# Two loads of the SSD gate, each as one transfer of 128 rows or as two of 120 and 8 rows

**Profile.** The page is one execution under the profiler, slowest core; times in us unless marked ns, Lnnn a source line. Parts: engine busy times, 40 slices in busy tenths (PEclk is TensorE's granted clock), DMA queues, the critical chain, the costliest instruction groups (busy, mean ns, idle before and its releaser), DMA issues.

```text
span 250.2 us, 3085 instructions; the slowest of 8 cores (245.2 to 250.2 us)
## 1 busy us (share of the span) xinstructions
PE 229.3 (92%) x1234; PEld 130.2 (52%) x1234; DVE 102.2 (41%) x179; ACT 74.4 (30%) x129; POOL 12.8 (5%) x27
## 2 busy tenths in 40 slices
PE   7799999999999999999999999999999998555890
PEld 7776587785573867656754353664332322112330
DVE  0389748699679046770617255212110010010003
ACT  2379344954177226121211064003000000000002
POOL 4005322000000000000000000000000000000000
PEclk9999999999999999999999999999999999999997
DMA  6999999999999999999999999999999999999801
GB/s 115 260 344 341 313 313 318 327 331 346 326 342 344 358 339 343 338 359 326 358 339 296 335 329 350 341 346 344 330 355 337 346 339 348 341 320 345 233 23 42
DMA packets 13278, 78.06 MB, mean 312 GB/s; under 512 B 1968, under 2 KB 2096, under 8 KB 4560
## 3 DMA queue, kind: packets, MB, share of 16 engines
q1 hardware_dynamic: 12144, 76.68, 91.0%
q0 software_dynamic: 752, 0.93, 2.7%
q10 hardware_dynamic: 368, 0.24, 0.3%
HBM read 77.20 MB, written 0.26 MB: 310 GB/s over the span
## 4 chain that ended last, share of the span: by engine, by line
PE 77%; DMA 17%; SPq 2%; DVE 1%; ACT 1%; issue 0%; DVEq 0%
PE ps L496 28%; DMA ring<-wstream 13%; PE ps L517 7%; PE ps L519 7%; PE ps L518 7%; PE ps L862 6%; DMA x_raw<-xw 4%; PE ps L711 3%; PE ps L483 2%; PE ps L484 2%; PE ps L485 2%; SPq L420 2%; PE ps L600 1%; PE ps L700 1%; PE ps L572 1%; PE ps L639 1%
## 5 line engine op out<-in xcount | busy, mean ns | idle before, releaser
L517 PE MATMUL ps<-xh,w_parts 128*128 128x512 f32 x80 | 32.3, 403 | 2.5 <-DVE xl L1177 2.5
L519 PE MATMUL ps<-xh,w_parts 128*128 128x512 f32 x80 | 31.2, 391 | 0.0
L518 PE MATMUL ps<-xl,w_parts 128*128 128x512 f32 x80 | 31.2, 390 | 0.0
L496 PE MATMUL ps<-ring,xn 128*64 128x512 f32 x128 | 29.1, 597 | 0.0
L496 PE MATMUL ps<-ring,h_t 128*64 128x512 f32 x112 | 25.3, 595 | 3.8 <-DMA ring<-wstream 3.8
L862 PE MATMUL ps<-more,hid_t 128*64 128x512 f32 x64 | 22.4, 598 | 3.9 <-DMA ring<-wstream 3.4
L1130 DVE TENSOR_TENSOR w_parts<-ring,w_parts 128x1024 fp32r<-128x1024 f32 x18 | 21.8, 1222 | 9.4 <-ACT w_parts L915 9.3
L1142 DVE SCALAR_TENSOR_TENSOR cacc<-pre,vec,cacc 128x512 f32<-128x512 f32 x30 | 22.5, 751 | 7.2 <-ACT cacc L926 6.5
L862 PE MATMUL ps<-ring,hid_t 128*64 128x512 f32 x64 | 22.1, 597 | 3.0 <-DMA ring<-wstream 3.0
L915 ACT CAST w_parts<-ring 128x1024 fp32r<-128x1024 f32 x18 | 18.7, 1043 | 16.7 <-DMA ring<-wstream 13.1
L1397 DVE TENSOR_SCALAR hid_tok<-ps 128x512 f32<-128x512 f32 x4 | 2.8, 692 | 41.9 <-PE ps L496 41.9
(11 more groups left out here) (254 smaller groups left out, 291.3 us busy)
## 6 DMA issues: line engine op xcount, KB each, us to landing
ring<-wstream SPq DMA_DIRECT2D x54, 1024.0 KB, 25.6
more<-wstream SPq DMA_DIRECT2D x14, 1024.0 KB, 23.1
ring<-wstream SPq DMA_DIRECT2D x4, 512.0 KB, 18.1
x_raw<-xw SPq DMA_DIRECT2D x4, 256.0 KB, 10.0
x_raw<-xw SPq DMA_DIRECT2D x2, 512.0 KB, 10.7
ring<-wstream SPq DMA_DIRECT2D x4, 256.0 KB, 23.2
bias<-relv_sb POOLq DMA_DIRECT2D x8, 48.0 KB, 7.0
poolw_sb<-poolw POOLq DMA_DIRECT2D x1, 256.0 KB, 7.7
```

What stands on the lines that cost most here:

```text
L496: mm = pe.matmul(ps[c * OWN:(c + 1) * OWN, bank, 0:width], x_of(k), slot(load)[:, at:at + width], start=(k == first), stop=(k == last))
L517: pe.matmul(ps[:, acc % 2, :], hi, xh[:, k, :], start=(k == 0), stop=False)
L518: pe.matmul(ps[:, acc % 2, :], hi, xl[:, k, :], start=False, stop=False)
L519: return pe.matmul(ps[:, acc % 2, :], lo, xh[:, k, :], start=False, stop=(k == KT - 1))
```

**Timings so far.**

| | before |
|---|---|
| median of 3 runs | 253.28 us |
| time of the profiled execution | 252.21 us |
| its span, slowest core (7) | 250.2 us |
| spans of cores 0 to 7 | 247.3, 248.5, 245.7, 248.3, 245.2, 248.8, 246.5, 250.2 us |
| PE busy | 229.3 us (92%) |
| DVE busy | 102.2 us (41%) |
| ACT busy | 74.4 us (30%) |
| moved by DMA | 78.06 MB, mean 312 GB/s |
| granted TensorE clock, mean of core 7 | 0.995 |

**Task.**

```python
h = rmsnorm(x, norm1_w)
proj = h @ w_in                       # gates | z | xBC | dt | q, k, v | u
y_ssd = ssd_mixer(z, xbc, dt_raw, ...)
y_att = swa_sink_attention(q, k, v, attn_sinks, rel_bias)
y_pool = pool_mixer(u, pool_w, pool_scale)
g_ssd, g_att, g_pool = jnp.split(jax.nn.sigmoid(gates), 3, axis=-1)
merged = (g_ssd * (y_ssd @ w_up_ssd) + g_att * (y_att @ w_up_attn)
          + g_pool * (y_pool @ w_up_pool))
x = x + merged @ w_out
h = rmsnorm(x, norm2_w)
x = x + jnp.square(jax.nn.relu(h @ w_mlp_in)) @ w_mlp_out     # 1024 -> 4096 -> 1024
return rmsnorm(x, final_norm_w)
```

**Change tried.** Loads 26 and 28 are each issued as two transfers, rows 0 to 119 and rows 120 to 127, on the same queue and to the same semaphore; the count that PE waits for in those two slots rises by 16 for each. The data, the slots, the order and every other load stay.

```diff
 X_PARTS = [(0, 1), (1, 2), (2, 4), (4, 6), (6, 7), (7, 8)]
+
+IN_ROWS, FIRST_ROWS = (26, 28), 120
 
 LAST_PARTS = [(0, 2), (2, 3), (3, 4)]
...
 def times_loaded(load):
 
-    return 16 * sum(SLOT[earlier] == SLOT[load] for earlier in STREAM[:STREAM.index(load) + 1])
+    return 16 * sum((1 + (earlier in IN_ROWS)) * (SLOT[earlier] == SLOT[load]) for earlier in STREAM[:STREAM.index(load) + 1])
...
                     sp.wait_ge(light_used, light_count(freed))
-                if n < LOADS - 2:
+                if n in IN_ROWS:
+                    for part in (slice(0, FIRST_ROWS), slice(FIRST_ROWS, P)):
+                        sp.dma_start(slot(n)[part, :], wstream[n, part]).then_inc(w_loaded[SLOT[n]], 16)
+                elif n < LOADS - 2:
                     sp.dma_start(slot(n), wstream[n]).then_inc(w_loaded[SLOT[n]], 16)
```

**Effect.** Run time went up by 3.1%.

The changed kernel takes 260.81 us (median of 5 runs, 259.20 to 262.47) beside 252.88 us (251.52 to 253.64): a ratio of 1.0311, 95% interval 1.027 to 1.0351. It is 7.9 us slower. The profiled execution took 259.20 us, and its slowest core, core 1, has a span of 257.2 us where the slowest before had 250.2.

What follows compares the result with a forecast made beforehand. The prediction took the arrival of weights to bound the kernel's end. It weighed 1.5 us of gain, if the relieved engine was the straggler, against 0.77 us of loss, and forecast 251.8 us, range 250.6 to 254.1.

Steps and rivals of the forecast that it cites:

- The end follows the arrival of the weights one for one: From 204.63 us on: 31.96 us of DMA, then 7.11 us of last projection, so the end follows the last loads.
- The shares: In the two split loads: 120 rows go to fifteen engines, the other eight one each to eight engines.
- issued by about 115 us: The two changed loads, issued by about 115 us, matter only by what they leave in the sixteen engines' queues.
- The two further issues on SP: Two more issues on SP's queue cost nothing, since SP waits 82.3 us for PE.
- a row was priced at 0.38 us: In the split loads: an engine moves an 8 KB row in 0.38 us, at 342 GB/s over all engines.
- 16 rows less for one engine against two more for eight: Over both loads: the last engine loses 16 rows, 6.1 us; eight engines gain two rows, 0.77 us.
- who is last: At the kernel's end: whether the change pays hangs on which engine finishes last; faster 0.50, within 0.3% 0.28, slower 0.22.
- 3.5 us of one engine at the end: DMA share at 236 to 240 us, read as one or two engines some 2.5 us behind the rest.
- 1.5 us of gain: At the end: if the relieved engine is the straggler, the end moves to the next slowest, 1.5 of 2.5 us.
- its way to a slower kernel: At the end: the straggler has two more rows and ends 0.77 us later, at 254.0 us; slower 0.22.

**Why the prediction was wrong.**

The forecast was 251.8 us with a range of 250.6 to 254.1, faster as the likeliest; measured were 260.81 us, 7.9 us above before and 6.7 above the top of the range.

**What held.** The end follows the arrival of the weights one for one: the last projection takes 7.11 us before and after and starts 7.0 us later, and the slowest core's span grows by 7.0 us. The shares are as forecast: 120 rows go to fifteen engines and 8 rows to eight, by the 14 more small packets in the trace. The forecast had the two loads issued by about 115 us; they are issued at 81.6 to 84.1 us, which changes no term of its sum. The two further issues on SP cost nothing: the same two loads cut by columns, also two transfers each, take 251.86 us beside 252.38 (ratio 1.0007).

**The step that failed: a row was priced at 0.38 us wherever it goes.** The forecast weighed 16 rows less for one engine against two more for eight, both at the rate of before. It had no term for how the other rows are dealt. Measured, the rate of all sixteen engines falls from 345 to 228 GB/s for 19 us, from 97 to 116 us (slowest cores), and an 8 KB packet takes 578 ns where it took 309. Summed from 90 to 126 us, 6.3 us of transfer are lost (mean of the cores), against a slowdown of 7.9 us. This is the main cause, and it is not the uneven shares: with 64 and 64 rows, or 112 and 16, all engines get the same eight rows of each load, and the kernel still takes 3.05% and 2.26% more. Nor is it the distance between the rows in HBM: reading every second row into the same partitions took 260.22 us, as slow as the change. Nor is it that a load comes in two transfers: cut by columns, it cost nothing.

**What the cause is.** It is which partitions the engines write. In the deciding pair, rows 0 to 63 of the two loads (the rest left out) came in eight transfers of eight rows, in both kernels from the same places in HBM. Written into eight neighbouring partitions, they held the rate between 100 and 110 us at 243 to 285 GB/s on the eight cores, a packet took 456 ns and the kernel 251.65 to 253.11 us; written into every fourth partition, so that each of the eight engines, with one row of each transfer, stays in partitions of its own, the rate was 311 to 357 GB/s, a packet 309 ns, and the kernel took 246.64 and 248.30 us. That the two transfers of 120 and 8 rows are slow for the same reason is argued, from the same signs (578 ns for a packet, a DMA share of 1.02) and because equal shares, other distances in HBM and one load in two transfers are ruled out; no run wrote the 120 and 8 rows into other partitions. The Trainium skill (SBUF — State Buffer, "Door 1: The DMA port swizzle") says that partitions reach SBUF by sixteen DMA ports, picked by bits 2 to 4 and bit 6 of the partition number; the same skill (DMA: Bandwidth & Descriptors, "The descriptor swizzle") says that a transfer of 128 rows gives each engine four neighbouring partitions and the four that lie 32 further, all of one port. By these, 128 rows give each engine a port of its own, and eight rows in every fourth partition do so for eight engines: the trace agrees, with 309 ns in both. No run shows the ports themselves, nor that the engines meet there at one time: that is the reading that fits. How the slow dealings map rows to engines in detail isn't shown either; a count of engines per port within one transfer was tried as a forecast (sixteen neighbouring partitions against sixteen that lie eight apart) and failed, with 258.28 and 259.19 us against 259.36.

**Why two loads cost as much as four.** The two split loads are 2 MB, yet 4.33 MB went by at the low rate. So at least as many bytes of loads that were not cut were slow too; that is measured. The likely mechanism is argued: the sixteen engines are out of step by 7 to 14 us between the first and the last landing of one load, and a load takes 3.1 us. While some engines are in load 26 others are in 27 or 28, and those with a well-dealt load share the way with those of a badly dealt one.

**The second step that failed: who is last.** I had read 3.5 us of one engine at the end as a straggler, and taken 1.5 us of gain from the chance that it was the one relieved. The landings say otherwise. After the change the first engine is about 7 us ahead of the median one, where the first was 1.9 to 2.6 us ahead before; the last one, from load 34 on, still lands 4.4 to 4.8 us behind the median. The trace does not name engines, but 16 rows at 0.38 us are 6.1 us, or 9.2 us at the slow 578 ns, and an engine that was 4.8 us behind would with them be 1.3 to 4.4 us ahead, not 7. So the relieved engine was not the last one, and even without the slow stretch nothing was likely to be gained at the end. A mean share over sixteen engines shows that some engine is late and not which.

**The smaller part: the two rows more on eight engines.** The 6.3 us are a mean over the engines, and the end follows the last one: the last landing of load 60, late in the kernel, comes 7.7 us later than before, beside a slowdown of 7.9 us. With even shares dealt badly it comes 5.2 to 5.8 us later (four kernels), with 120 and 8 rows 7.7 us (this kernel and the one that reads every second row of HBM). So about 2 us of the 7.7 go with the uneven shares. The forecast gave two more rows 0.77 us as its way to a slower kernel; at 578 ns a row they are 1.2 us.

**What stays open.** No run isolates the uneven shares from the bad dealing, and each kernel has one profiled execution here. The times separate the two less clearly than the landings: 259.21 us with 64 and 64 rows, 257.74 with 112 and 16, 260.22 with 120 and 8 rows from every second row of HBM, each beside 252.38 us. In the pair with half the rows, 1.9 us of the 4.9 us between the two kernels are the rate between 90 and 126 us; what sets the rest is open.

**What to carry to other kernels.**

This kernel is fed by one stream of weights, and it paid at the end for a slow stretch in which PE waited for nothing; so look at the GB/s of a stretch and not at its DMA share, which was 1.01 at 345 GB/s and 1.02 at 228. Cut a load of 128 partitions by columns and not by rows: by columns it cost nothing here, and every cut by rows over the full load, for only 2 MB of 78, cost 2.3 to 3.3%. Before work is moved off an engine, make sure that it is the late one: a mean share over sixteen engines does not tell.

**What the hardware showed that I had not expected.**

- Sixteen DMA engines look fully busy at two thirds of their rate: packets of 8 KB of 309 ns at 345 GB/s, of 578 ns at 228 GB/s.
- The low rate is nearly the same for every bad dealing of the full 128 rows, 208 to 243 GB/s from 97 to 116 us on the slowest cores, whether a load comes in two or eight transfers and whether the engines' shares start 8, 64 or 128 KB apart in HBM. With half the rows, on eight engines, it is 307 GB/s in the same window.
- After the slow stretch some engines catch up: in the changed kernel's steps of 2 us the mean of the cores reaches 413 GB/s near 118 to 122 us, above the 342 of the steady stream, with packets of 310 to 314 ns (medians of the cores).
- In the kernel before, the last of a load's sixteen landings comes 4.7 to 5.1 us behind the median one from load 25 to load 60, and the lag does not grow: whichever engine it is, it is late and no slower than the others. That it is the same engine each time the trace does not show.
